# Decay rows of a chunked delta-rule stage read back by broadcast DMA, with the q·k masks and one product moved in the order

### What does this kernel compute?

```python
def chunk_gated_delta(q, k, v, g, beta, s0):
    q = q.astype(F32) * (dk ** -0.5)
...
    gc = jnp.cumsum(ch(g.astype(F32)), axis=-1)
...
    lower = idx[:, None] >= idx[None, :]
    strict = idx[:, None] > idx[None, :]
    decay = jnp.exp(jnp.where(lower, gc[..., :, None] - gc[..., None, :], -jnp.inf))
    a = jnp.where(strict, jnp.einsum('bhncd,bhnsd->bhncs', kb, kc) * decay, 0.0)
    t_inv = lax.linalg.triangular_solve(eye + a, ...)
...
    qk = jnp.einsum('bhncd,bhnsd->bhncs', qc, kc) * decay
...
    def step(s, xs):
        v_new = u_i - jnp.einsum('bhcd,bhde->bhce', w_i, s)
        o = jnp.einsum('bhcd,bhde->bhce', qd_i, s) + jnp.einsum('bhcs,bhse->bhce', qk_i, v_new)
        s = s * gl_i[..., None, None] + jnp.einsum('bhcd,bhce->bhde', kd_i, v_new)
        return s, o
```

### What does the change do?

The decays no longer come from a product for each chunk. The cumulative sums of all log decays, which the start of the mixer already made in PSUM, are copied, turned and written once to DRAM; for each pair three DMAs of 128 x 1024 numbers broadcast rows of sums over all partitions into `AT`. `spread` is now a clamped difference in place, and `exp` reads it from SBUF. The 24 `decay` products of each pair are gone. `pt` leaves the scan and its end and stands beside the solve; the scratch of masked q·k products has six places instead of three. `P1` of the next pair moves into the scan, `P2` to its end, and for pair 0 some of its `z` products move ahead. Banks, the products beside the last solve and the turns of pair 7 are moved to suit, and the Sync queue issues all eight `back_turned` transfers, of which ScalarE's queue issued four. The diff, cut:

```diff
     def scaled(j, *chunks):
-        return [(what, j, c) for c in chunks for what in ("qk", "at")] + [("pt", j, c) for c in chunks]
+        return [(what, j, c) for c in chunks for what in ("qk", "at")]
+
+    def masked(j):
+        return [("pt", j, c) for c in (0, 1, 3, 4, 2, 5)]
 
     def grams(*chunks):
-        return [x for c in chunks for x in (("spread", 0, c), ("decay", 0, c))]
+        return [x for c in chunks for x in (("spread", 0, c), ("exp", 0, c))]
...
+    yield "ab", 4
...
+    z = unit(0, 2, "P1") + unit(0, 2, "P2")
+    yield from (("gram", 0, 0), ("gram", 0, 1), *scaled(0, 0), p[14], *scaled(0, 1))
     yield from (*grams(4, 2), *conv(0, 2), p[15])
-    yield from (("exp", 0, 4), ("exp", 0, 2), ("gram", 0, 4), ("gram", 0, 2), *grams(3), *scaled(0, 4))
-    yield from (("exp", 0, 3), *scaled(0, 2), ("gram", 0, 3), *scaled(0, 3), *grams(5), ("exp", 0, 5))
-    yield from (("gram", 0, 5), *scaled(0, 5), *unit(1, 0, "P1"), *conv(0, 3))
+    yield from (("gram", 0, 4), ("gram", 0, 2), *grams(3), *z[:1], *scaled(0, 4))
+    yield from (*scaled(0, 2), ("gram", 0, 3), *z[1:3], *scaled(0, 3), *grams(5))
+    yield from (*z[3:], ("gram", 0, 5), *scaled(0, 5), *unit(1, 0, "P1"), *conv(0, 3), ("pair_add", 0, 2, "P2"))
...
-            yield from unit(k, 0, "P2") + unit(k, 0, "P6")
+            yield from (unit(k, 0, "P6") if j else unit(1, 0, "P2") + unit(1, 0, "P6"))
...
+            yield from masked(j)[:3]
...
+            yield from masked(j)[3:]
...
-            within = [[("spread", k, 0)], [("spread", k, 3)], [("spread", k, 4), ("exp", k, 0), ("exp", k, 1)],
-                      [("spread", k, 2)], [("spread", k, 5)], [("gram", k, 4)]]
-            after = [[("spread", k, 1), ("kn", k)], [("decay", k, 0), ("decay", k, 1)],
-                     [("gram", k, 0), ("decay", k, 3)], [("gram", k, 1), ("decay", k, 4)],
-                     [("exp", k, 3), ("decay", k, 2), ("gram", k, 3), ("exp", k, 4)], []]
+            within = [[], [("spread", k, 0)], [("exp", k, 0), ("exp", k, 1), ("spread", k, 3)], [("spread", k, 4)],
+                      [("spread", k, 2)], [("spread", k, 5), ("gram", k, 4)]]
+            after = [[("kn", k)], [("spread", k, 1)], [("gram", k, 0)], [("gram", k, 1)],
+                     [("exp", k, 3), ("gram", k, 3), ("exp", k, 4)], []]
+            if k < 7:
+                after[1] += unit(k + 1, 0, "P1")[:1]
+                after[2] += unit(k + 1, 0, "P1")[1:]
...
-            yield "decay", k, 5
             yield "exp", k, 2
             yield "exp", k, 5
-            yield from scaled(k, 4)[:2]
+            yield from scaled(k, 4)
             yield "sum_o", j
-            yield from unit(k + 1, 0, "P1") if k < 7 else [("mod_k", 4, 0)]
+            yield from unit(k + 1, 0, "P2") if k < 7 else [("mod_k", 4, 0)]
             yield "gram", k, 2
             yield "gram", k, 5
-            yield from scaled(k, 2, 5)[:4]
-            yield from (("pt", k, c) for c in (4, 2, 5))
+            yield from scaled(k, 2, 5)
...
-        GRAM = (0, 1, 1, 3, 0, 3)
+        def gram_bank(j, c):
+            return ((0, 1, 1, 3, 0, 3) if j == 7 else (0, 1, 0, 0, 1, 1))[c]
...
-        PAIR_BANKS = ((7, 6, 5), (1, 0, 7), (0, 1, 4))
-
-        def pair_banks(j, p):
+        PAIR_BANKS = ((3, 6, 5), (1, 0, 7), (0, 1, 4))
+
+        def pair_banks(j, p, name):
+            if (j, p) == (0, 2):
...
+            def rows_in(j, g):
+
+                a = j * 3072 + g * 1024
+                e.dma_start(AT[:, g * 1024:(g + 1) * 1024], D["gsum"][a:a + 1024].partition_broadcast(128)).then_inc(
+                    *landed(f"rows_in{g}", j))
...
+                elif what == "ab" and which == [4]:
+                    e.wait_ge(*at("ab_gt"))
+                    for a, n in ((0, 128), (128, 64)):
+                        e.dma_start(D["gsum"][a * 128:(a + n) * 128].rearrange("(r n) -> r n", n=128),
+                                    vd[0:n, a:a + 128]).then_inc(*landed("gsum_out", a))
+                    e.wait_ge(*at("gsum_out", 128))
+                    for g in range(3):
+                        rows_in(0, g)
+                elif what == "w" and which[1] < 7:
+                    e.wait_ge(*at("inv_pe", which[1], which[2], "w", 64))
+                    rows_in(which[1] + 1, which[2])
...
-                    for q in range(0, 8, 2):
+                    for q in range(8):
                         back_turned(e, which[0], q).then_inc(*landed("back_turned", which[0], q))
...
+                elif step == 4:
+                    e.wait_ge(*at("ab_G"))
+                    take_banks(4)
+                    e.transpose(ps[:, 4, 0:128], gt[:, 0:128], ident)
+                    e.transpose(ps[0:64, 4, 128:256], gt[:, 128:192], ident).then_inc(*mark("ab_pe", "rows"))
+                    leave_banks(("ab_gt",), 4)
...
-            def decay(j, c):
-                b = GRAM[c]
-                e.wait_ge(*at("spread", j, c))
-                take_banks(b)
-                for h in range(2):
-                    for d in range(2):
-                        a = place(c, d, h)
-                        m = e.matmul(ps[:, b, a - c * 512:a - c * 512 + 128], AT[:, a:a + 128],
-                                     K("tri", d * 128, d * 128 + 128), start=True, stop=True)
-                m.then_inc(*mark("inv_pe", j, c, "E"))
-                leave_banks(("inv_act", j, c, "E"), b)
-
...
+                    e.activation(gl, ps[:, 4, 0:192], ACT.Exp)
+                    for d in range(2):
+                        m = copy(gt.rearrange("p (j c h d) -> p d c j h", j=8, c=6, h=2)[:, d],
+                                 ps[:, 5, d * 96:d * 96 + 96].rearrange("p (c j h) -> p c j h", c=6, j=8))
+                    m.then_inc(*mark("ab_G"))
...
             def spread(j, c):
 
 
-                if j:
-                    e.wait_ge(*at("inv_pe", j - 1, c // 2, "w", 64))
-                else:
-                    e.wait_ge(*at("ab_neg"))
+                e.wait_ge(*at(f"rows_in{c // 2}", j))
                 for h in range(2):
                     for d in range(2):
-                        a = place(c, d, h)
-                        m = copy(AT[:, a:a + 128], K("strict", d * 128, d * 128 + 128), scale=cols(gt, c, d, 2 * j + h, 1))
+                        a, x = place(c, d, h), j * 24 + c * 4 + h * 2 + d
+                        m = e.activation(AT[:, a:a + 128], AT[:, a:a + 128], ACT.Relu, bias=gt[:, x:x + 1], scale=-1.0)
                 m.then_inc(*mark("spread", j, c))
 
             def exp(j, c):
-                e.wait_ge(*at("inv_pe", j, c, "E"))
+                e.wait_ge(*at("spread", j, c))
                 if j:
                     e.wait_ge(*at("scan_o_pe", j - 1, LEFT[c]))
-                e.activation(PT[:, c * 512:c * 512 + 512], ps[:, GRAM[c], :], ACT.Exp).then_inc(*mark("inv_act", j, c, "E"))
+                e.activation(PT[:, c * 512:c * 512 + 512], AT[:, c * 512:c * 512 + 512], ACT.Exp, scale=-1.0).then_inc(
+                    *mark("inv_act", j, c, "E"))
 
             def gram(j, c):
+                e.wait_ge(*at("ab_neg"))
+                e.wait_ge(*at("inv_act", j, c, "E"))
                 e.wait_ge(*at("inv_pe", j, c, "KK"))
                 for h in range(2):
                     for d in range(2):
                         a = place(c, d, h)
-                        m = copy(AT[:, a:a + 128], ps[:, GRAM[c], 0:128], scale=cols(nbeta, c, d, 2 * j + h, 1))
+                        m = copy(AT[:, a:a + 128], ps[:, gram_bank(j, c), 0:128], scale=cols(nbeta, c, d, 2 * j + h, 1))
...
-                    for q in range(1, 8, 2):
-                        back_turned(e, j, q).then_inc(*landed("back_turned_side", j, q))
...
             def qk_of(c):
 
-                lane = {0: 0, 1: 1, 3: 2, 4: 0, 2: 1, 5: 2}[c]
-                return rsA[:, 256 * lane:256 * lane + 256].rearrange("p (d s) -> p d s", d=2)
+                lane, x = {0: (0, rsA), 1: (1, rsA), 3: (2, rsA), 4: (0, sqA), 2: (1, sqA), 5: (2, sqA)}[c]
+                return x[:, 256 * lane:256 * lane + 256].rearrange("p (d s) -> p d s", d=2)
 
             def qk(j, c):
-                before = {4: 0, 2: 1, 5: 3}.get(c)
                 e.wait_ge(*at("inv_act", j, c, "KB"))
-                if before is not None:
-                    e.wait_ge(*at("inv_dve", j, before, "PT"))
-                e.tensor_tensor(qk_of(c), bc(ps[:, GRAM[c], 128:256], 1, [128, 2, 128]),
+                e.tensor_tensor(qk_of(c), bc(ps[:, gram_bank(j, c), 128:256], 1, [128, 2, 128]),
                                 K("tri").rearrange("p (d s) -> p d s", d=2), MUL).then_inc(*mark("inv_dve", j, c, "QK"))
 
...
```

More of the change, by code:

```diff
@@ L308, in dn_order @@
     yield p[13]
-    yield from (("exp", 0, 0), ("exp", 0, 1), ("gram", 0, 0), ("gram", 0, 1), *scaled(0, 0), p[14], *scaled(0, 1))
+    z = unit(0, 2, "P1") + unit(0, 2, "P2")
+    yield from (("gram", 0, 0), ("gram", 0, 1), *scaled(0, 0), p[14], *scaled(0, 1))
     yield from (*grams(4, 2), *conv(0, 2), p[15])
```

(91 more changed lines are left out.)

### Where does the old version spend its time?

The page is one execution under the profiler, slowest core; times in us unless marked ns, Lnnn a source line. Parts: engine busy times, 40 slices in busy tenths (PEclk is TensorE's granted clock), DMA queues, the critical chain, the costliest instruction groups (busy, mean ns, idle before and its releaser), DMA issues.

```text
span 2864.8 us, 37203 instructions
## 1 busy us (share of the span) xinstructions
PE 2721.9 (95%) x15106; PEld 1870.2 (65%) x15106; DVE 1490.6 (52%) x2932; ACT 932.3 (33%) x2229; POOL 375.0 (13%) x276
## 2 busy tenths in 40 slices
PE   8799999999999899999999989999999999999997
PEld 3557677677676657644644336588676673688886
DVE  4466776767767627522333434433356321777732
ACT  1426456464463622022333213222224311222200
POOL 0221120211211100000000012122123220000031
PEclk9899999999999999999999999999999999999999
DMA  5120221202202154221000112021222112221220
GB/s 228 46 46 21 68 38 38 57 21 68 57 18 57 62 169 176 72 83 59 30 30 23 39 40 79 30 89 59 78 115 87 45 74 95 82 89 73 93 84 30
DMA packets 104653, 196.69 MB, mean 69 GB/s; under 512 B 81857, under 2 KB 87617, under 8 KB 92961
## 3 DMA queue, kind: packets, MB, share of 16 engines
q1 hardware_dynamic: 69248, 189.01, 18.7%
q10 hardware_dynamic: 35232, 5.28, 1.4%
HBM read 182.73 MB, written 11.53 MB: 68 GB/s over the span
## 4 chain that ended last, share of the span: by engine, by line
PE 85%; DVE 7%; ACT 5%; issue 1%; DMA 1%; ACTq 1%; SPq 0%; DVEq 0%
PE ps L1379 11%; PE ps L1846 10%; PE ps L2046 9%; PE ps L1293 7%; PE ps L1593 6%; PE ps L2074 4%; PE ps L1863 3%; PE ps L1986 3%; PE ps L1724 2%; PE ps L1474 2%; PE ps L1459 2%; PE ps L1736 2%; PE ps L1420 2%; ACT arena L2104 1%; PE ps L1563 1%; PE ps L1551 1%
## 5 line engine op out<-in xcount | busy, mean ns | idle before, releaser
L2103 ACT ACTIVATE arena<-ps 64x128 f32<-64x128 f32 (+10 forms) x699 | 273.1, 408 | 803.1 <-PE ps L1379 200.5
L1379 PE MATMUL ps<-arena 128*128 128x385 f32 x1232 | 425.6, 496 | 16.2 <-ACT arena L2103 16.2
L1379 PEld LDWEIGHTS ps<-arena 128*128 128x128 f32 x1232 | 230.4, 192 | 169.2 <-issue 17.5
L1846 PE MATMUL ps<-arena 128*128 128x256 f32 x1456 | 327.7, 379 | 2.0 <-ACT arena L2103 2.0
L1846 PEld LDWEIGHTS ps<-arena 128*128 128x128 f32 x1456 | 270.6, 190 | 40.2 <-issue 5.7
L2046 PE MATMUL ps<-arena 128*128 128x256 f32 x1176 | 254.6, 378 | 0.0
L2046 PEld LDWEIGHTS ps<-arena 128*128 128x128 f32 x1176 | 222.1, 189 | 32.7 <-issue 0.5
L1293 PE MATMUL ps<-arena 128*128 128x512 f32 x496 | 220.6, 603 | 14.7 <-DVE arena L3138 5.1
L1293 PEld LDWEIGHTS ps<-arena 128*128 128x128 f32 x496 | 94.8, 192 | 138.9 <-issue 128.2
L2104 ACT ACTIVATE arena<-ps,arena 128x128 f32<-128x128 f32 x544 | 156.3, 380 | 76.4 <-PE ps L1527 45.9
L1593 PE MATMUL ps<-arena 128*128 128x512 f32 (+1 forms) x512 | 172.0, 491 | 0.3 <-DVE arena L2967 0.3
(11 more groups left out here) (361 smaller groups left out, 4289.4 us busy)
## 6 DMA issues: line engine op xcount, KB each, us to landing
arena<-in_ada_w SPq DMA_DIRECT2D x12, 2048.0 KB, 8.9
arena<-in_w_up SPq DMA_DIRECT2D x11, 2048.0 KB, 8.0
arena<-in_w_dil SPq DMA_DIRECT2D x9, 2048.0 KB, 7.9
arena<-in_w_dn SPq DMA_DIRECT2D x8, 2048.0 KB, 8.8
arena<-in_w_gate SPq DMA_DIRECT2D x6, 2048.0 KB, 8.3
arena<-in_w_down SPq DMA_DIRECT2D x4, 2816.0 KB, 9.5
arena<-in_att_in SPq DMA_DIRECT2D x5, 2048.0 KB, 7.9
arena<-in_w_z SPq DMA_DIRECT2D x8, 1024.0 KB, 4.8
```

The source lines that it names most:

```text
L1379: m = e.matmul(ps[:, bank, 0:HALF_PAD], left[:, k], right[:, k], start=first and k == 0, stop=k == 3, skip_group_check=not first)
L1846: m = e.matmul(ps[:, bank, 0:256], left[:, k], right[:, k], start=first and k == 0, stop=k == 3, skip_group_check=not first)
L2103: return e.activation(out, x, ACT.Copy)
```

### How long did it take before?

| what | before |
|---|---|
| median of 3 executions | 2869.92 us (2868.41 to 2871.49) |
| the profiled execution, its time | 2866.64 us |
| its span | 2864.8 us |
| granted TensorE clock, mean | 0.985 of full |
| PE, matmul, busy | 2721.9 us (95%) |
| VectorE busy | 1490.6 us (52%) |
| ScalarE busy | 932.3 us (33%) |
| GpSimd busy | 375.0 us (13%) |
| TensorE's share of the chain that ended last | 85% |

### What was predicted before the run?

TensorE, hardly ever idle, was taken to bound pairs 1 to 7. From 2870 us, less 43 for decay products, less 4 for the step before each exponential, plus 11 given back: 2834 us, range 2820 to 2856.

### What happened to the run time?

New time over old: 0.9979, so close to no change.

The changed kernel takes 2865.4 us (median of 20 executions, 2857.4 to 2870.7), the kernel before 2871.4 us (20 executions, 2867.2 to 2874.4). The ratio is 0.9979, with an interval of 0.9972 to 0.9985: faster by 6 us, where 36 us were forecast. The profiled execution of the changed kernel took 2870.7 us, the longest of its 20, so its span (2868.9 us) is not the one to compare; its rows show where time goes inside the mixer. The granted TensorE clock of the 20 executions is 0.977 to 0.981 of full, that of seven executions of the kernel before, taken with the first four experiments, 0.980 to 0.984.

The account below looks back on a forecast made before the run.

Parts of the forecast that it names:

- the 24 decay products of each pair: TensorE in the scan: removing them saves about 5.4 us a pair, 43 us over eight pairs, nearly all on the path.
- all that the change costs elsewhere: Scan waits on ScalarE, masks behind the solve and turned transfers on one queue give back 1.4 us a pair, 11 us.
- three masks of 1.89 us: VectorE behind the solve: they stand ahead of the turns and bank-freeing additions, within the 1.4 us a pair given back.
- the shorter way to the exponential: Before each exponential, the step from ScalarE through TensorE and back goes, saving 4 us, mostly in pair 0.
- The scan's waits for ScalarE: With less TensorE work, the scan waits on ScalarE in some steps, within the 1.4 us a pair given back.
- Putting all turned transfers on one queue: Before the first join: eight transfers take twice the 1.85 us; slack from issue to join, 10 us before, should just last.
- The 2.6 us of products: Ahead of the first join: products it would lose, leaving less slack for the turned transfers to land.
- Late broadcasts: Broadcasts land late or hold up transfers around the solve; TensorE waits some 7 us a pair, about 2883 us; slower: 0.05.

Follow-up runs that it names:

- the first four experiments: Changed kernel with masks back in the scan 2824.8 us, masks behind the turns 2843.6, turned transfers over two queues 2856.5; kernel before with masks moved 2907.6 us.

### Why was the prediction wrong?

**What it got right.** The forecast took 43 us for the 24 decay products of each pair (5.4 us a pair), nearly all of it on the path. The products were never taken out alone, but all that was run agrees with that term. With the masks already beside the solve, the products and the rest of the change brought 42.2 us (2907.6 to 2865.4 us). With the masks left in the scan, they brought 45.2 us (2869.95 to 2824.8 us), and a pair took 113.3 us instead of 118.3, 5.0 us less.

**The main cause.** The gain was given back by another part of the same change, the six decay masks (the product of masked q·k and decay) that moved from the scan to both sides of the solve. Put back into the scan, they leave a kernel of 2824.8 us instead of 2865.4. Moved alone in the kernel before, they made it 37.6 us slower. Two comparisons so give 38 to 41 us for the move, against 42 to 45 us for the products and the rest, and what is left, about 5 us by these runs, is the measured gain of 6 us.

**How they cost that.** In the scan, three of the masks of a pair ran under the work of other engines (the scan of a pair took 38.8 us with its masks and 38.8 us without), and the last three ran while the blocks were already on their way to DRAM. Beside the solve, three stand in VectorE's order ahead of the solve, which every later step of the pair waits for, and three ahead of the copy that frees the banks of the turns. In the changed kernel the solve started 12.2 us behind its blocks instead of 8.6 and ended 1.6 us later behind them, and TensorE waited 3.3 us for that copy in each of six pairs, 19.7 us from 190 to 1060 us. The chain that ended last, which had run over TensorE's products there, now ran over VectorE's masks and solve. A pair took 119.0 us, and 113.3 us with the masks in the scan.

**The clock on top.** Behind the wait of 3.3 us the granted clock of the changed kernel fell in five of the six pairs: its mean is 0.83 over 300 to 310 us, for instance, which is 1.7 us of work, and at the same place of the pair it was 1.00 in the kernel before and with the masks in the scan. Over the whole kernel the granted clock was 0.977 to 0.981 in the changed kernel and 0.982 to 0.985 with the masks in the scan. An estimate from the middles of these ranges, 0.0045 of some 2850 us, puts about 13 us of the 40 down to the clock.

**Why they were so long.** Three masks took 1.89 us in the kernel before, and 4.06 and 2.96 us in the two new places. The single instructions of GpSimd (POOL) and VectorE (DVE) in the changed kernel, beside one solve, show it (start us, us):

```profile
636.14 2.08 POOL L3508 TENSOR_TENSOR arena<-arena 128x512 f32<-128x512 f32 x1 [1.91 <-PE ps L1420]
637.00 1.77 DVE L2890 TENSOR_TENSOR arena<-arena 128x512 f32<-128x512 f32 x1
...
638.79 1.72 POOL L3511 TENSOR_TENSOR arena<-arena 128x512 f32<-128x512 f32 x1 [0.57 <-PE ps L1420]
639.29 1.76 DVE L2890 TENSOR_TENSOR arena<-arena 128x512 f32<-128x512 f32 x1
```

The first mask ends 0.55 us behind the end of GpSimd's instruction (638.77 against 638.22), and the third ends 0.54 us behind the next one (641.05 against 640.51). A mask alone takes 0.69 us. So each of these two does nearly all its work when GpSimd has finished. The Trainium skill, in "SBUF — State Buffer", section "SBUF: two separate sides", says that an operation of VectorE with two inputs in SBUF and an operation of GpSimd that reads SBUF take a shared pair of ports as a lock, for the whole instruction, and that the loser waits. The trace agrees with it: 1.77 us beside GpSimd, 0.69 us alone. The runs with GpSimd's sums cut to 4 of 128 columns put a price on it. The kernel with the moved masks went from 2865.4 to 2829.9 us, the one with the masks in the scan from 2824.8 to 2820.6 us. The difference, 31 us, is what it costs to have the masks beside GpSimd's sums, with all that follows from it: longer masks (45.9 instead of 26.5 us for 42 of them), sums held up, and the falls of the clock, of which the kernel with short sums has none from pair 1 to pair 6. The other 9 us of the 40.6 are the masks' work and place themselves.

**The step that failed, as it was put.** The prediction gave all that the change costs elsewhere (masks, waits of the scan, transfers on one queue) 1.4 us a pair, 11 us. It read the masks as "three masks of 1.89 us" behind the solve. It left out the three ahead of the solve, where there was next to no slack (4.06 us of masks put the start of the solve off by 3.6 us), took the duration from a place where GpSimd was idle, and had the masks cost no more than part of their length, where they made TensorE wait and its clock fall. The masks alone measure about 40 us.

**The smaller terms.** The 4 us expected from the shorter way to the exponential in pair 0 did not come. TensorE waited there 8.4 us in front of the decay products before. After the change it waits 10.1 us for the masked q·k on VectorE and 9.0 us for an addition, and the solve of pair 0 starts at 164.57 us instead of 161.85. With the masks back in the scan it starts at 161.58, so part of the loss is the masks' and the rest of the change gains 0.3 us there. The scan's waits for ScalarE, which were feared, are small: the scan's output products waited 4.7 us for it, in eight waits over all pairs. Putting all turned transfers on one queue was called a matter of slack that "should just last". In the steady pairs it did, since splitting them again left the pair at 119.0 us; with the masks back in the scan two of the steady pairs wait for them, 0.6 and 0.2 us. In pair 0 it did not: the join waited 2.43 us, the granted clock then stood at 0.50 (1.2 GHz) for 12 to 14 us, and with the transfers split again the kernel took 2856.5 us, 9 us less. That this place explains most of the 9 us is read from one profiled execution of each kernel, where it is 7.1 of 11.7 us. The masks in the scan and the transfers over two queues were not run together. The 2.6 us of products that the prediction saw the first join lose ahead of it were a misreading: in the same pair of both profiles 24 products stood between the issue of these transfers and the join. The Trainium skill says of this clock, in "TensorE: Matmul & The Clock Gate", section "Part 1: The HAM clock gate (the "warmup" mystery)", that "the default state is throttled, and activity releases the throttle"; the trace agrees in so far as the mean clock rose from 0.50 (200 to 204 us) to 0.89 (204 to 208 us) and 1.00 (208 to 212 us) while TensorE had worked without a gap since 190.31 us.

**The rival.** Late broadcasts, named as the strongest way to a slower kernel, did not occur in the scans. For the pair whose scan starts at 590.49 us they were issued at 585.33 us, and the first use at 598.56 us waited for none; the median from issue to landing over the 21 from 190 to 1060 us is 5.1 us. ScalarE waited for them once in the mixer, 1.0 us, in pair 0.

### What carries over to other kernels?

Price every part of a change that moves work, not only the part that removes it: a mask that was free in one place cost more than its own length in another, because it stood ahead of the step that sets the pace of the loop. Take the duration of a two-input VectorE operation from a stretch in which GpSimd does what it will do in the new place. A wait of TensorE can cost more than its length: the 3.3 us of one wait here took the clock with it in five of six pairs. And when a large removal moves the time little, put back the moved parts one at a time: one run here showed 40 us.

### What did the runs show of the hardware?

A 128x512 product of two operands in SBUF took 0.69 us on VectorE alone and 1.77 us when it met a GpSimd sum of the same size (1.27 us alone, up to 2.08 us when it met VectorE). Over 42 masks the mean went from 687 ns to 1147 and 1333 ns, and back to 686 ns with the sums cut to almost nothing.

One wait of 2.43 us of TensorE, right behind a stretch of full clock, was followed by 12 to 14 us at half of it. A wait of 3.3 us, the same one in six pairs of one execution, was followed by a shorter fall in five of them (mean clock 0.83 over ten microseconds, 1.7 us of work) and by none in the sixth, where the clock stayed at 1.00 from 655 us on:

```profile
655.00:660.00 5.00, 2.52 (x8) 1.14 (x6) 5.00 (x7) 0.45 (x1) 3.70 (x3) 1.00 0.38 90
```
